# Reordering weight loads, output starts and one TensorE step in a hybrid pooling, SSM and mixture-of-experts layer

## What was changed

The load of wo_ssm goes ahead of the first w_mod third. The second halves of expert 0's up weights and both halves of expert 1's down weights go ahead of the four thirds of gate 1; the two loads of x for the residual go between the third and the fourth. The first up half of expert 1, issued on its own after the second step of `glu_mm`, goes to the other loads of expert 1, behind `mix_mm` 4. The first half of the third down place waits for `outs_started`. PE puts x2 into all four output banks before the gate product, and not two before, one after it and one after the counts. In each pass PE does the fourth gate and up product before the scatter of the first half, not after it. The first increment of `out_copy` by 4 moves on VectorE from before the first slot mask to just ahead of the loop.

```diff
@@ SyncE
+            sp.wait_ge(S("u_ssm_mm"), 4)
+            sp.dma_start(wo_ssm, w_out_v[:, 4:8, :]).then_inc(S("wo_ssm_in"), 16)
             sp.wait_ge(S("mod_used"), 14)
             last_third(0, 0)
...
             last_third(3, 0)
-            sp.wait_ge(S("u_ssm_mm"), 4)
-            sp.dma_start(wo_ssm, w_out_v[:, 4:8, :]).then_inc(S("wo_ssm_in"), 16)
...
             gu_load(sp, 0, 0, 0, "up")
-
+            gu_load(sp, 0, 0, 1, "up")
+
+            sp.wait_ge(S("hp_ready"), 1)
+            for half in range(2):
+                down_load(sp, lambda j: j, half, (1,))
             for j in range(4):
                 sp.wait_ge(S("mod2_used"), 2 * j + 2)
                 last_third(j, 1)
-            sp.wait_ge(S("y_mm"), 1)
-            for t in range(NT):
-                sp.dma_start(x2[:, t, :], x[0, t * P:(t + 1) * P]).then_inc(S(f"xres_in{t}"), 16)
-            gu_load(sp, 0, 0, 1, "up")
-            sp.wait_ge(S("hp_ready"), 1)
-            for half in range(2):
-                down_load(sp, lambda j: j, half, (1,))
+                if j == 2:
+                    sp.wait_ge(S("y_mm"), 1)
+                    for t in range(NT):
+                        sp.dma_start(x2[:, t, :], x[0, t * P:(t + 1) * P]).then_inc(S(f"xres_in{t}"), 16)
             down_load(sp, lambda j: j, 0, (3,))
-            sp.wait_ge(S("glu_mm"), 2)
-            gu_load(sp, 1, 1, 0, "up")
             sp.wait_ge(S("mix_pool"), 1)
...
             sp.wait_ge(S("mix_mm"), 4)
-            gu_load(sp, 1, 1, 0, "gate")
+            gu_load(sp, 1, 1, 0)
             gu_load(sp, 1, 1, 1)
 
-            sp.wait_ge(S("xa_ready"), 3)
+            sp.wait_ge(S("outs_started"), 1)
             down_load(sp, lambda j: j, 0, (2,))
-            sp.wait_ge(S("outs_started"), 1)
             sp.wait_ge(S("ss2_ready"), NT)
@@ TensorE
-            def start_output(n):
-
-                t = n // 2
+            def start_outputs(t):
+
                 pe.wait_ge(S("x2_ready"), t + 1)
-                return pe.matmul(ps[:, n, :], ident, x2[:, t, 512 * (n % 2):512 * (n % 2) + 512], start=True, stop=False,
-                                 skip_group_check=True)
+                for n in (2 * t, 2 * t + 1):
+                    mm = pe.matmul(ps[:, n, :], ident, x2[:, t, 512 * (n % 2):512 * (n % 2) + 512], start=True, stop=False,
+                                   skip_group_check=True)
+                if t == NT - 1:
+                    mm.then_inc(S("outs_started"), 1)
...
-            start_output(0)
-            start_output(1)
+            start_outputs(0)
+
+            start_outputs(1)
             gate_product().then_inc(S("gate_mm"), 1)
-            start_output(2)
...
-            start_output(3).then_inc(S("outs_started"), 1)
...
                 turn_hidden(i, 1)
+                gate_up(i, 3)
                 pe.wait_ge(S("out_copy"), 4 * i + 4)
                 pe.wait_ge(S("pt_copy"), i + 1)
                 scatter(0)
-                gate_up(i, 3)
@@ VectorE
             dve.wait_ge(S("gate_mm"), 1)
-            dve.sem_inc(S("out_copy"), 4)
             tt(Pm, iota4, columns(posx, slice(0, 4)), ALU.is_equal).then_inc(S("slots"), 1)
...
+            dve.sem_inc(S("out_copy"), 4)
             dve.wait_ge(S("g2_ready"), 1)
             with dve.Fori(0, last_four) as i:
```

More of the change, by code:

```diff
@@ L341, in _ @@
             gu_load(sp, 0, 0, 0, "up")
-            for j in range(4):
-                sp.wait_ge(S("mod2_used"), 2 * j + 2)
-                last_third(j, 1)
-            sp.wait_ge(S("y_mm"), 1)
-            for t in range(NT):
-                sp.dma_start(x2[:, t, :], x[0, t * P:(t + 1) * P]).then_inc(S(f"xres_in{t}"), 16)
             gu_load(sp, 0, 0, 1, "up")
@@ L352, in _ @@
                 down_load(sp, lambda j: j, half, (1,))
+            for j in range(4):
+                sp.wait_ge(S("mod2_used"), 2 * j + 2)
+                last_third(j, 1)
+                if j == 2:
+                    sp.wait_ge(S("y_mm"), 1)
+                    for t in range(NT):
+                        sp.dma_start(x2[:, t, :], x[0, t * P:(t + 1) * P]).then_inc(S(f"xres_in{t}"), 16)
             down_load(sp, lambda j: j, 0, (3,))
-            sp.wait_ge(S("glu_mm"), 2)
-            gu_load(sp, 1, 1, 0, "up")
             sp.wait_ge(S("mix_pool"), 1)
```

## The computation

```python
hx = modulate(rmsnorm(x, g_mix[l]), x_sh1, x_sc1)        # shifts and scales come from silu(c) @ w_mod + b_mod
ux = hx @ w_in[l]
...
ssm_x = ssm_output(...)                                  # two scans, GELU, then y * sigmoid(y @ w_glu + b_glu)
pool_x = pool_mixer(...)
x = x + x_g1 * (jnp.concatenate([pool_x, ssm_x], axis=-1) @ w_out[l])
hx2 = modulate(rmsnorm(x, g_ffn[l]), x_sh2, x_sc2)
eidx, gate = route(hx2, w_router, b_router)              # top-2 of 32 experts
y = moe(hx2, eidx, gate, w_gate[l], w_up[l], w_down[l])  # (silu(h @ w_gate) * (h @ w_up)) @ w_down, width 512
x = x + x_g2 * y
return rmsnorm(x, g_final)
```

## Where the time went without the edit

| | before |
|---|---|
| median of 3 runs | 644.51 us |
| lowest and highest | 643.84, 647.94 us |
| the profiled execution's own time | 643.84 us |
| its span in the trace | 641.7 us |
| mean granted clock of TensorE | 0.976 |
| PE busy | 581.3 us (91%) |
| DVE busy | 196.5 us (31%) |
| ACT busy | 132.1 us (21%) |
| bytes moved | 249.02 MB, mean 388 GB/s |

### One profiled run, no edit

How to read it: one execution, slowest core, us unless ns; L and a number is a source line. 1 busy time by engine, 2 the same in 40 slices (tenths; PEclk the granted TensorE clock), 3 DMA queues, 4 the chain that set the end, 5 groups by cost and what they waited for, 6 DMA issues and landing times.

```text
span 641.7 us, 9324 instructions
## 1 busy us (share of the span) xinstructions
PE 581.3 (91%) x3774; PEld 243.5 (38%) x3774; DVE 196.5 (31%) x427; ACT 132.1 (21%) x229; POOL 50.9 (8%) x101
## 2 busy tenths in 40 slices
PE   1999997899999997999999899979979996999986
PEld 0454554465543342334334233323423342334331
DVE  7998589988720020010002001000100020010003
ACT  7761142032222120102112020111020111102112
POOL 3795000010010000000000000000000000000000
PEclk9999999999999997999999899979998998999998
DMA  8993789999999999999999999999999999999992
GB/s 322 421 400 128 277 286 321 406 412 419 388 362 422 420 422 420 421 421 392 424 421 422 421 422 423 421 421 422 421 423 421 422 422 422 422 422 380 413 413 81
DMA packets 43609, 249.02 MB, mean 388 GB/s; under 512 B 4776, under 2 KB 7480, under 8 KB 17216
## 3 DMA queue, kind: packets, MB, share of 16 engines
q1 hardware_dynamic: 40808, 243.93, 93.5%
q10 hardware_dynamic: 2424, 3.68, 1.8%
q0 software_dynamic: 352, 1.07, 0.5%
HBM read 244.46 MB, written 2.11 MB: 384 GB/s over the span
## 4 chain that ended last, share of the span: by engine, by line
PE 59%; DMA 17%; DVE 2%; ACT 1%; issue 1%; SPq 1%; DVEq 0%; ACTq 0%
PE ps L887 25%; PE ps L927 17%; DMA wts<-in_w_up 14%; PE ps L860 4%; PE ps L866 3%; DMA rc<-in_w_down 3%; PE ps L821 2%; PE ps L903 1%; PE ps L727 1%; ACT ra L1169 1%; PE ps L783 1%; PE ps L743 1%; SPq L246 0%; DVE ra L1618 0%; PE ps L888 0%
## 5 line engine op out<-in xcount | busy, mean ns | idle before, releaser
L887 PE MATMUL ps<-wts,ra 128*64 128x512 f32 x512 | 237.1, 617 | 23.1 <-DMA wts<-in_w_up 23.1
L888 PE MATMUL ps<-wts,ra 128*64 128x512 f32 x512 | 237.1, 617 | 0.0
L887 PEld LDWEIGHTS ps<-wts,ra 128*64 128x64 f32 x512 | 69.4, 142 | 169.6 <-issue 137.8
L927 PE MATMUL ps<-wts,ra 128*32 128x512 f32 x512 | 111.4, 593 | 1.5 <-DMA rc<-in_w_down 1.5
L927 PE MATMUL ps<-rc,ra 128*32 128x512 f32 x512 | 111.4, 593 | 0.0
L1233 DVE TENSOR_TENSOR ra<-ra,ps 128x256 f32<-128x256 f32 x32 | 13.5, 422 | 260.4 <-ACT ra L1175 260.4
L1169 ACT COPY ra<-ps 128x512 f32<-128x512 f32 x32 | 33.5, 1047 | 218.3 <-PE ps L888 218.3
L888 PEld LDWEIGHTS ps<-wts,ra 128*64 128x64 f32 x512 | 69.4, 142 | 0.0
L927 PEld LDWEIGHTS ps<-wts,ra 128*32 128x32 f32 x512 | 29.7, 110 | 74.2 <-issue 73.5
L1233 DVE TENSOR_TENSOR cb<-ps,ra 128x512 f32<-128x512 f32 x32 | 22.1, 692 | 105.0 <-PE ps L927 105.0
L1164 ACT COPY ra<-ps 128x512 f32<-128x512 f32 x32 | 18.8, 586 | 143.0 <-PE ps L860 143.0
(11 more groups left out here) (234 smaller groups left out, 509.4 us busy)
## 6 DMA issues: line engine op xcount, KB each, us to landing
wts<-in_w_up SPq DMA_DIRECT2D x64, 1024.0 KB, 17.2
wts<-in_w_gate SPq DMA_DIRECT2D x64, 1024.0 KB, 15.3
wts<-in_w_down SPq DMA_DIRECT2D x30, 1024.0 KB, 16.8
rc<-in_w_down SPq DMA_DIRECT2D x30, 1024.0 KB, 20.5
wts<-in_w_mod SPq DMA_DIRECT2D x16, 1024.0 KB, 14.1
r<-in_w_mod SPq DMA_DIRECT2D x6, 1024.0 KB, 12.1
wts<-in_w_out SPq DMA_DIRECT2D x2, 2048.0 KB, 15.1
wts<-in_w_in SPq DMA_DIRECT2D x2, 1024.0 KB, 19.8
```

The source lines that it names most:

```text
L887: pe.matmul(ps[0:64, 4 + b, :], st, Wg[b][:, k, :], start=(k == 0), stop=(k == KD - 1))
L888: mm = pe.matmul(ps[64:128, 4 + b, :], st, Wu[b][:, k, :], start=(k == 0), stop=(k == KD - 1))
L927: mm = pe.matmul(ps[32 * j:32 * j + 32, BANKS[n], :], hid[:, j, f, SLOTS * t:SLOTS * t + SLOTS], Wd[j][:, f, 512 * h:512 * h + 512], start ...
```

## A guess before measuring

It took the kernel as bound by weight loads at 420 GB/s from the first expert product on. Sum: 644.5 + 2.7 (late thirds) + 2 (increment) - 0.7 = 648.5 us, range 643.5 to 652.5.

## Timing with the edit

Change in run time: +1.3%.

| | before | after |
|---|---|---|
| median of 14 runs each | 644.84 us | 653.28 us |
| lowest and highest | 642.23, 650.3 us | 650.8, 656.32 us |
| the profiled execution's own time | 643.84 us | 656.37 us |
| its span in the trace | 641.7 us | 654.2 us |
| mean granted clock | 0.976 | 0.967 |

The ratio is 1.0130, 95% interval 1.0107 to 1.0153: 8.4 us slower (6.9 to 9.9).

The account below looks back on a forecast made before the run.

Parts of the forecast that it names:

- The thirds land 7.4 us later, the GLU products slip by 4.1 us, TensorE waits, 2.7 us: Ahead of the expert stage: the first w_mod third lands near 141.7 us behind 3 MB more, delaying TensorE by 2.7 us.
- The increment costs 2 us: At the first gate and up product: its releasing increment now follows VectorE's fills, ending at 179.8 us; 2 us more.
- TensorE's new order only reorders a load-bound pass: 0: In each expert pass: moving the gate and up product ahead of the scatter only reorders TensorE under the loads; 0.
- The output starts save nothing, since the slot masks release the gather: Before the expert stage: issuing the third and fourth output start earlier saves nothing, as the slot masks release the gather.
- Loading earlier brings up to 1 us: Around slices 11 and 12, where the load rate sags: loading earlier brings little, perhaps 1 us.
- delaying the start of the expert stage costs its full length: At 177.88 us, when the expert stage starts taking buffers: any delay of this start costs its full length.
- the 0.7 us gain that the prediction's sum counted: In the forecast sum: 0.7 us subtracted from the time, listed there without a label.

## Afterwards

### Why the direction was right and the size wrong

The change costs 8.4 us (1.30%); the prediction said 4 us, 648.5 us, with a range that ended at 652.5 where the median is 653.28. The step that failed most is the first term of its sum, the cost of the late w_mod thirds: it was set at 2.7 us and measured 5.6. A second term, TensorE's new order, was set at 0 and cost 3.0 us alone.

**The main cause.** Three weight loads of 1 MB, which nothing needed before 178 us, went ahead of the w_mod thirds on which the GLU products depend. With those three put behind the thirds and everything else of the change kept, the kernel took 649.17 us, +2.8 us instead of +8.4. With only the new order of loads it took +6.1 us (3.4 to 8.8), and with that order and the thirds first 0.5 us less than before (1.9 less to 1.0 more). That the late thirds are the main cause is shown from both sides.

**"The thirds land 7.4 us later, the GLU products slip by 4.1 us, TensorE waits, 2.7 us": mechanism right, size too small.** The first third took 16.2 us to land instead of 9.1, VectorE waited 3.5 us for it, the GLU products slipped from 145.16 to 148.04 us and TensorE waited 2.3 us. The 2.7 us were near the wait, but this term measured 5.6 us in the whole change (3.2 to 8.0) and 6.6 us (3.6 to 9.6) between the two kernels that have the new loads alone and differ only in it. The prediction's sum held waits alone and took every row at full clock. In the traces of the whole change, of the loads alone and of the kernel with the increment put back, the eight products behind the wait took 5.37 us instead of 3.60. This was not so in the trace with TensorE's order put back (3.67 us after a 2.2 us wait). So 1.8 us is what such a stretch costs where it falls. How much of the missing 3 us slow clock explains on average stays open: a kernel that filled TensorE's wait with extra matmuls added 5.3 us of them, more than the wait, and took 5.3 us more than before. A rough estimate can be had from the mean granted clock of each execution. Over 69 executions of the kernel before, 0.001 less of it goes with 0.5 us more. It was 0.970 on average in the whole change and 0.973 with the thirds first; with the new loads alone 0.968, and 0.973 with the thirds first. By that, 1 to 2 of the missing 3 us go with the clock; it is a correlation, and no run isolated it. In the trace of the loads alone the stretch from the first gate product to the end is also 2.5 us longer than before (466.3 against 463.8 us); its cause stays open.

The Trainium skill, page "DMA: Bandwidth & Descriptors", section "Queues, rings and completion order", says that on each DMA engine descriptors are consumed in ring order. The landing time of 16.2 us, 7.1 us more behind 3 MB more in a queue that moves 1 MB in 2.5 us, agrees.

**"The increment costs 2 us": right.** VectorE's move of the increment that lets the first gate product start made TensorE wait 2.8 us, of which 1.0 us lies between VectorE's last fill (184.85 us) and the product (185.84 us), a stretch that the 2 us left out. Put back in the whole change it gave 2.6 us (0.1 to 5.1); alone it cost 2.5 us (0 to 5).

**"TensorE's new order only reorders a load-bound pass: 0": this step failed, as far as it was measured.** With the fourth gate and up product ahead of the first scatter, and nothing else changed, the kernel took 3.0 us more (0.5 to 5.5); with the old order put back in the whole change it took 1.1 us less, within the noise. So a cost is shown once, just clear of the noise, and its size stays open. From 330 to 560 us both kernels move 422 GB/s, and no cost can be seen there. Where the third and the last pass begin the load stream is not full, though the prediction took it as full throughout: 413 and 407 GB/s (280 to 330 and 560 to 620 us) before, 403 and 390 after the change, 402 and 396 with the new order alone, 409 and 407 with the old order put back. One way to a cost would be that the 1.7 us scatter used to run while the last weights of the pass ahead were on their way, and now runs after they have landed. That is argued from the order of the instructions, and the traces don't single it out. Over all kernels but the one with the extra matmuls, those with the old order gave 402 to 413 and 400 to 407 GB/s in the two windows, those with the new one 400 to 403 and 390 to 403; and from the first gate product to the end the former took 463.8 to 466.3 us, the latter 464.4 to 468.4: worse on the whole, but overlapping.

**"The output starts save nothing, since the slot masks release the gather": the outcome right (+0.2 us alone, -2.2 to +2.6), the reason not.** With the third and fourth start moved up alone, the gather no longer stood behind the fourth, and the first gate product began at 175.94 us, 1.9 us earlier than before; its trace is 0.6 us shorter (641.1 us) and the time did not gain, in an interval that just holds the 1.9 us. In the whole change the starts stand between the logits and the counts too, and in its trace, with slow clock at 171 us, VectorE waited 1.6 us for the counts.

**"Loading earlier brings up to 1 us", "delaying the start of the expert stage costs its full length": not contradicted, and not shown either.** No gain was measured, -0.5 us (-1.9 to +1.0) with the thirds first, an interval that also holds the 0.7 us gain that the prediction's sum counted. The kernel with the new loads and the thirds first began its expert stage at 177.54 us, 0.3 us ahead of before. With the loads alone the stage began 5.0 us later and the time rose by 6.1 us; with the increment alone it began 2.6 us later and the time rose by 2.5 us. But where the output starts alone let it begin 1.9 us earlier no gain was measured. Another explanation, that the stretch near 160 us in which the load stream runs dry costs time, fell: with the thirds first the stream was short by 1.5 us there, at no cost; with the loads alone it was short by 5.6 us, and still had moved 60.9 MB when the first gate product began, as the kernel before had (61.0 MB).

### What to carry to other kernels

In one ordered queue that is full, a prefetch placed ahead of a load that a computation is waiting for makes that load land 2.4 us later per MB here (7.1 us behind 3 MB), while the prefetch itself gained nothing here, as its consumer starts later anyway: sort loads by when they are needed, not by when their place is free. "Load-bound" must be read window by window: where GB/s lies below the rest (here 413 and 407 against 422) a reordering of another engine can't be taken as free. But compare such windows with more than one trace of the same order, since here they differed by up to 11 GB/s without it. And a range for a change that adds waits to TensorE should be wider on the slow side than the waits themselves.

### What the runs showed of the hardware

TensorE's granted clock fell to its lower level (1.2 of 2.4 GHz) for some 3 to 7 us at a time, in places that differ between executions of the same instructions. The kernel with only TensorE's new order does until about 185 us exactly what the kernel before does, but its trace has the clock at 0.59 from 166 to 168 us and 0.72 from 172 to 178 us, where the trace of before stays at 1.00. A wait of 1.9 to 2.5 us for the GLU products was followed by slow products in three traces and by products at full clock in one (3.67 us for the eight, after 2.2 us); and in the trace of the whole change with the thirds first the clock was 0.57 from 164 to 172 us though TensorE was busy for all 8 us:

```profile
164.00:172.00 8.00, 8.00 (x19) 4.20 (x18) 5.49 (x30) 0.26 (x1) 0.11 (x1) 0.57 0.99 417
```

The Trainium skill, page "TensorE: Matmul & The Clock Gate", section "HAM oscillation — how this bites in real kernels", describes waits for DMA, longer ones than these, after which the next products start at the lower clock. Three of the four traces show such a fall behind their shorter wait and one doesn't, and falls without a wait occur too. What set them here stays open; one trace should not be used to size such a stretch.
